# Fifteen residual-stream tiles transposed through the sync engine's DMA queue, with the low parts made two blocks after the joins

## The chip, the cores and the metric

The kernel runs on one core of a Trainium2 chip. The metric is device time in microseconds (us) of one launch. The core has TensorE (PE in the profile, with its weight loads as PEld), VectorE (DVE), ScalarE (ACT), GpSimd (POOL) and SyncE (SP), each with its own instruction stream; they wait for one another on semaphores.

## The reference, cut to what matters

A residual stream `x` of 256 tokens by 2048 features goes through six layers. Two hybrid layers (an mLSTM and a gated linear recurrence) come first, then a final RMS norm, then four layers of kinds A, B, C, A (gMLP, forgetting attention, differential attention, gMLP), each with a memory attention beside it.

```python
def hybrid_layer(x, ...):                      # twice
    u = rms_norm(x, norm_g)
    p = u @ w_in
    ...
    return x + jnp.concatenate([y_a, y_b], axis=-1) @ w_out

def second_block(x, mem, ...):
    for i in range(4):
        h = rms_norm_2(x, norm_g[i])
        z = h @ w_in
        ...
        branch = jnp.concatenate([mix_out, mem_out], axis=-1) * jax.nn.silu(gate)
        x = x + branch @ w_out[i]
```

Everything is float32. At every boundary between two layers (five of them) the rows of `x`, tokens on the partitions, have to become the transposed operand of the next layer's input projection, features on the partitions.

## The kernel before

**Blocks.** All weights are streamed. The unit is a *block*: 256 rows by 512 columns of a weight matrix (512 KB). SP loads it into one of four ring buffers (`weights_raw`, line 751), ACT rounds it to its high part (`weights_hi`, line 933), DVE subtracts to get the low part (`weights_lo`, line 1249), and PE multiplies activations and weights as high*high, high*low and low*high (lines 1697 to 1699): 12 matmuls of 128x512 a block. Eight blocks make a chunk of 512 output columns. Activations are kept transposed as pairs `u_hi`/`u_lo` (input projections) and `y_hi`/`y_lo` (output projections), 16 tiles of 128 features each.

**One list for all engines.** `make_plan` writes a list of slots. A slot holds at most one block and, behind it, *pieces* of other work. Every engine walks the same list in the same order and does its own share. In the slot of block n, ACT and DVE first split block n + 3, and ACT may do so when PE has finished block n - 1; SP may load block n when DVE has split block n - 4. So an engine that waits in a piece holds up the splits behind it.

**Two ways to transpose a tile of 512 features.** `tp`: PE does 8 transposes of 128x128 into the PSUM bank `tr`, ACT writes the high part with the gain (4 instructions, line 1030), DVE the low part (4 instructions). `xbar`: an `apart` piece on ACT separates the 16-bit halves of the numbers (2 instructions, line 992); a `turn` piece ISSUE = 8 slots on makes SP issue one DMA transpose (line 756); a `join` piece JOIN = 5 slots on makes ACT wait for the landing, put the halves together again (2 instructions, line 999) and write the high part (4 instructions with a gain by tile, line 1013), and in the same slot DVE writes the low part. SP runs ahead of the other engines in the list, which is why its piece has the larger slot number. Before the change, 18 tiles go by `xbar`, all of them outputs of a mixer (source `o`).

**The end of a layer.** The output projection has four chunks. The first two are interleaved (`pair`, ends 6 and 8). Counting its blocks from 0, the chunks for the residual columns 0 to 3 end at slots 14, 16, 24 and 32, and block 32 is the first of the next layer. At slot o where chunk j ends, DVE adds the accumulator to `x` (`ox`, line 1555) behind its split of block o + 3; then ACT squares and sums it (`sq`, line 974); at slot o + 1 stands the tile's transpose, before the change always `tp`. The next layer's chunks read tile j in blocks 2j and 2j + 1 (slots 32 + 2j and 33 + 2j). The gain of the norm goes in with the tile; the row factor is applied to the outputs.

**Between the first block and the second** the final norm is written over `x` by `fnorm` pieces on DVE at slots 34 to 37, each followed by another `sq` on ACT.

**Buffers.** `APART` names for each buffer where the halves and the turned halves lie in the work area. `apart` waits until DVE has made the low part of the tile that used the same buffer before.

Of the kernel before, what the change touches and what calls it, by code (L numbers as in the profile page):

```python
# [52 lines left out]
NPAR = 224  # L53
# [78 lines left out]
EMPTIED = {"hn": "hn_out", "vt": "vt_out", "cq": "cq_x", "cx": "cx_x", "mv": "mv_out", "to": "to_out",  # L132
           "gt": "gt_out", "zb": "zb_out", "ge": "ge_x", "ox": "ox_out"}

ISSUE, JOIN = 8, 5

# [96 lines left out]
def make_plan():  # L235
    pl = Plan()
# [8 lines left out]
        pl.piece(slot + ISSUE, "turn", at=q, buf=buf)  # L245
        return q

    def xbar(slot, src, ready, dst, kt0, gain, buf):

        q = apart(slot, src, ready, buf)  # L250
        return pl.piece(slot + JOIN, "join", dst=dst, kt0=kt0, gain=gain, at=q, buf=buf)

    def tiles(pieces, signal="tp_lo", where=(0, 2, 4, 6)):
        if signal == "tp_lo":
# [28 lines left out]
    xt = []  # L283
# [15 lines left out]
    for l in range(2):  # L299
# [68 lines left out]
        xt = []  # L368
        oxs = pl.pair(*((("w_out", l, CH * j, D), "tok", "y", "ox", dict(j=j, store=False)) for j in range(2)),
                      (6, 8), need=tiles(lr, "yb_lo"))  # L370
        for j in range(4):
            if j >= 2:
                ox = pl.chunk(("w_out", l, CH * j, D), "tok", "y", "ox", j=j, store=False)
                oxs.append((ox, pl.here()))
            ox, o = oxs[j]
            pl.piece(o, "sq", j=j, ready=("ox_out", ox))
            xt.append(tp(o + 1, "x%d" % j, ("ox_out", ox), "u", 4 * j,
                         ("par2", FGN + 4 * j, 1) if l else ("par", NPAR + NG + 4 * j, 1)))


    pl.piece(h0 + 12, "load_fg")
# [6 lines left out]
    for i in range(4):  # L388
# [45 lines left out]
        if kind == "A":  # L434
            pl.piece(base + 3, "wst_in", a=i // 3)
            pl.piece(base + 20, "wst", a=i // 3, r=0)
            pl.piece(base + 21, "wst", a=i // 3, r=1)
            for j in range(3):
                pl.chunk(w_in + (MIXW + CH * j, 0), "tok", "u", "ge", to=("vg", j), need=need)
                pl.piece(pl.here() + 1, "lst", a=i // 3, j=j)  # L440
                need = None
            pl.piece(base + 3 + 4 * (i == 0), "rs", dst="x", times="f" if i == 0 else None)
            for j in range(3):
                pl.piece(pl.here() + 2 + 2 * j, "ln", a=i // 3, j=j)
            queries(col_mq, 4, ("par2", MQ + i, "mem"), "qt")
            gate(3)
            tm = attention("mem", 3, pl.here() - NB + 4)
            ts = []
            for grp in range(3):
                pl.chunk(w_in + (CH * grp, 0), "tok", "u", "ge", to=("ug", grp))  # L450
                gate(grp)
                sv = pl.piece(pl.here() + 1, "sv", grp=grp)
                ts.append(tp(pl.here() + 4, "o", ("sv_out", sv), "y", 8, None) if grp == 2 else
                          xbar(pl.here() + 4, "o", ("sv_out", sv), "y", 4 * grp, None, "a"))
        else:
            queries(col_mq, 4, ("par2", MQ + i, "mem"), "qt", need=need)
            pl.piece(base + 3, "rs", dst="x")
            gate(3)
            tm = attention("mem", 3, pl.here() - NB + 4)
            if kind == "B":  # L460
                pl.piece(base + 6, "rxd")
                pl.piece(base + 7, "rx")
                pl.piece(base + 6, "gates_w", cols=MH, weights=("b_w_in_2", 0, 3 * MIXW))
                g = pl.piece(base + 9, "gates_mm", xt=xt[3])
                pl.piece(base + 12, "gates_in", g=g, l=2, two=False)
                gate_rows(base + 13, False)
                pl.piece(base + 21, "gates_col", g=g, two=False)
                pl.piece(base + 21, "spread", l=2)
            ts = []
            sub, gq, gk = (4, BQ, BK) if kind == "B" else (8, CQ, CK)  # L470
            for grp in range(3):
                queries(CH * grp, sub, ("par2", gq, kind), "qt")
                queries(MIXW + CH * grp, sub, ("par2", gk), "kt")
                pl.chunk(w_in + (2 * MIXW + CH * grp, 0), "tok", "u", "vt", rs="x", store=None)
                h = pl.here()
                gate(grp)

                if kind == "B" and grp:
                    pl.piece(h - 4, "spread_in", grp=grp)
                ts.append(attention(kind, grp, h - 3 if kind == "B" else h - 4))  # L480
# [6 lines left out]
        for j in range(4):  # L487
            if j >= 2:
                ox = pl.chunk(("w_out_2", i, CH * j, 0), "tok", "y", "ox", j=j, store=i == 3)
                oxs.append((ox, pl.here()))  # L490
            ox, o = oxs[j]
            if i < 3:
                pl.piece(o, "sq", j=j, ready=("ox_out", ox))
                xt.append(tp(o + 1, "x%d" % j, ("ox_out", ox), "u", 4 * j,
                             ("par2", NG2 + 16 * (i + 1) + 4 * j, 1)))
    return pl.close()


# [20 lines left out]
def program(nc, A, out):  # L519
    pl = make_plan()  # L520
    V, SC_E, T, G = nc.vector, nc.scalar, nc.tensor, nc.gpsimd
    with ExitStack() as ctx:
# [38 lines left out]
        def view(t, at, *dims):  # L561
# [4 lines left out]
            if len(dims) == 3:  # L566
# [67 lines left out]
        DECAY = sb("lru_decay", [P, 2, 16])  # L634

        APART = {"u0": (W, 8464, 9488), "u1": (W, 10512, 11536), "q": (W, 4612, 12560), "m": (W, 10512, 11536),
                 "a": (W, 6656, 7680), "b": (QKB, 0, 1024)}

        def halves(buf):
            t, a, _ = APART[buf]  # L640
# [119 lines left out]
        def _(pool):  # L760
# [53 lines left out]
            for n in range(pl.here()):  # L814
                for p in pl.at[n]:
# [72 lines left out]
                    elif k == "wst_in":  # L888

                        wait(pool, "ox_out", p.last.get("ox"))  # L890
                        pool.dma_start(WS, A["a_w_s_2"][p.a].rearrange("h t s -> t h s")).then_inc(sem("ws_in"), 16)
                        wait(pool, "fn_out", 4)
                        pool.dma_start(BSR[0:MH], A["a_b_s_2"][p.a]).then_inc(sem("ws_in"), 16)
                    elif k == "cb":
                        pool.wait_ge(sem("tb_st"), 16)
                        if p.n == 0:
                            wait(pool, "rs_hr", p.last["rs"])
                            bias_in(0)
                        if p.n + 1 < MH:

                            if p.n:
                                pool.wait_ge(sem("cb_out"), p.n)
                            bias_in(p.n + 1)

                        wait(pool, "lg_l", p.last.get("lg"))
                        pool.wait_ge(sem("bt_in%d" % (p.n % 2)), 16 * (P // TBC) * (p.n // 2 + 1))
                        b, bm = BT[p.n % 2], BM[p.n % 2]
                        G.tensor_tensor(bm[:, 0:128], b[:, 128:256], CST[:, C_BLK:C_BLK + 128], ALU.add)
                        G.tensor_tensor(bm[:, 128:384], b, CST[:, C_BLK + 128:C_BLK + 384], ALU.add).then_inc(sem("cb_out"), 1)  # L909
# [13 lines left out]
        def _(act):  # L923
# [27 lines left out]
            for n in range(pl.here()):  # L951
# [6 lines left out]
                for p in pl.at[n]:  # L958
# [20 lines left out]
                    elif k == "apart":  # L979
# [5 lines left out]
                            act.wait_ge(sem("kv_st"), 16 * 8)  # L985
                            act.wait_ge(sem("tb_st"), 16)
                        else:
                            wait(act, "jn_lo", last.get(("join", p.buf)))
                        for t in range(2):
                            src = (XT[:, t] if p.src == "xt" else O[:, t] if p.src == "o" else  # L990
                                   X[:, t, CH * int(p.src[1]):CH * int(p.src[1]) + CH])
# [241 lines left out]
        def _(dve):  # L1233
# [22 lines left out]
            for n in range(pl.here()):  # L1256
# [6 lines left out]
                for p in pl.at[n]:  # L1263
# [37 lines left out]
                    elif k == "tp":  # L1301
                        hi, lo = ACTS[p.dst]
                        for j in range(4):
# [9 lines left out]
                                i = stt(w, src, param(p.gain, j), h, ALU.mult, ALU.subtract)  # L1313
                            if j % 2:
                                i.then_inc(sem("tp_lo"), 1)
                    elif k == "join":
                        hi, lo = ACTS[p.dst]
                        x = joined(p.buf)
                        for h in range(2):
# [239 lines left out]
                    elif k == "fnorm":  # L1559
                        dve.wait_ge(sem("fg_in"), 16)  # L1560
                        wait(dve, "rs_hr", last["rs"])
                        wait(dve, "tp_pe", last["tp"])
                        cs = slice(CH * p.j, CH * p.j + CH)
                        for t in range(2):
                            i = stt(X[:, t, cs], X[:, t, cs], RSTD["f"][:, t:t + 1], FG[:, cs], ALU.mult, ALU.mult)
# [369 lines left out]
```

## Time and profile before

| | us |
|---|---|
| median of 3 runs | 3285.38 (3285.24 to 3286.81) |
| the profiled execution, its own time | 3287.08 |
| its span, first to last instruction | 3285.3 |
| PE busy in the span | 3274.6 |
| DVE busy | 2085.7 |
| ACT busy | 1748.3 |
| mean granted TensorE clock | 0.999 |

The profile's page shows busy time by engine, the chain of work that ended last, the costliest groups of instructions, and the DMA issues; the trace behind it answers for any stretch. "Granted clock" is the share of full speed that the throttle gave TensorE. Rows are shown further down.

### The profile page before, as it was taken

What the parts mean: (1) busy time and instruction counts of PE and PEld (TensorE: products, weight loads), DVE (VectorE), ACT (ScalarE), POOL (GpSimd) and SP (SyncE); (2) the same over time, 40 slices, a digit from 0 to 9 for tenths busy, and PEclk for the clock granted to TensorE, in tenths of its full rate; (3) what the DMA queues carried; (4) which work ended last, traced back from release to release, by engine and by line L of the source; (5) the groups of instructions that cost most, each with busy time, mean ns of one, the idle gap of its engine ahead of it and who ended that gap; (6) DMA issues with size and microseconds to landing.
All of it is one profiled execution on the core that took longest, in us unless ns stands there. A gap on an engine that the chain in (4) does not pass through costs nothing.

```text
span 3285.3 us, 39697 instructions
## 1 busy us (share of the span) xinstructions
PE 3274.6 (100%) x15310; PEld 2728.1 (83%) x15310; DVE 2085.7 (63%) x2843; ACT 1748.3 (53%) x2322; POOL 173.9 (5%) x241
## 2 busy tenths in 40 slices
PE   9999999999999999999999999999999999999999
PEld 7888888888888888888888888888888888888887
DVE  6557655756757755657667665665565677757564
ACT  5554555546654455546655564455544555545563
POOL 2000000000000000000000000000000322200000
PEclk9999999999999999999999999999999999999999
DMA  8665666565565566565567665566656566665565
GB/s 273 211 200 172 207 190 188 192 191 175 182 185 179 187 198 194 185 200 174 184 197 223 186 209 181 170 178 187 193 181 190 168 181 180 193 207 186 183 199 173
DMA packets 352060, 626.77 MB, mean 191 GB/s; under 512 B 58428, under 2 KB 60804, under 8 KB 351488
## 3 DMA queue, kind: packets, MB, share of 16 engines
q1 hardware_dynamic: 339248, 590.49, 58.1%
q0 software_dynamic: 10336, 27.45, 2.7%
q10 hardware_dynamic: 2288, 6.30, 0.5%
q8 instruction: 121, 1.98, 0.3%
q14 instruction: 67, 0.55, 0.1%
HBM read 608.10 MB, written 6.62 MB: 187 GB/s over the span
## 4 chain that ended last, share of the span: by engine, by line
PE 98%; DVE 1%; DMA 0%; ACT 0%; issue 0%; SPq 0%; ACTq 0%
PE acc L1697 30%; PE acc L1699 30%; PE acc L1698 30%; PE tr L1784 1%; PE nm L1887 1%; PE tr L1766 1%; PE tr L1697 0%; PE tr L1699 0%; PE tr L1875 0%; PE tr L1698 0%; PE sc L1861 0%; DMA weights_raw<-in_w_mem_kv_dram 0%; PE sc L1852 0%; DVE weights_lo L1249 0%; PE tr L1887 0%; PE sc L1866 0%
## 5 line engine op out<-in xcount | busy, mean ns | idle before, releaser
L1249 DVE TENSOR_TENSOR weights_lo<-weights_raw,weights_hi 128x1024 fp32r<-128x1024 f32 x1103 | 1343.9, 1230 | 922.7 <-ACT weights_hi L933 918.7
L933 ACT ACTIVATE weights_hi<-weights_raw 128x1024 fp32r<-128x1024 f32 x1103 | 1160.5, 1058 | 1079.0 <-PE acc L1699 1034.0
L1697 PE MATMUL acc<-weights_hi,u_hi 128*128 128x512 f32 x3136 | 1238.2, 395 | 0.0
L1699 PE MATMUL acc<-weights_hi,u_lo 128*128 128x512 f32 x3136 | 1222.8, 390 | 0.0
L1698 PE MATMUL acc<-weights_lo,u_hi 128*128 128x512 f32 x3136 | 1221.6, 390 | 0.0
L1697 PEld LDWEIGHTS acc<-weights_hi,u_hi 128*128 128x128 f32 x3136 | 589.2, 188 | 123.8 <-issue 4.3
L1699 PEld LDWEIGHTS acc<-weights_hi,u_lo 128*128 128x128 f32 x3136 | 588.9, 188 | 123.6
L1698 PEld LDWEIGHTS acc<-weights_lo,u_hi 128*128 128x128 f32 x3136 | 589.4, 188 | 119.1
L1697 PE MATMUL acc<-weights_hi,y_hi 128*128 128x512 f32 x1280 | 502.6, 393 | 1.3 <-DVE y_lo L1253 1.2
L1699 PE MATMUL acc<-weights_hi,y_lo 128*128 128x512 f32 x1280 | 498.7, 390 | 0.0
L1698 PE MATMUL acc<-weights_lo,y_hi 128*128 128x512 f32 x1280 | 498.2, 389 | 0.0
L1697 PEld LDWEIGHTS acc<-weights_hi,y_hi 128*128 128x128 f32 x1280 | 240.4, 188 | 51.8 <-DVE y_lo L1253 2.2
L1699 PEld LDWEIGHTS acc<-weights_hi,y_lo 128*128 128x128 f32 x1280 | 240.3, 188 | 50.2
L1698 PEld LDWEIGHTS acc<-weights_lo,y_hi 128*128 128x128 f32 x1280 | 240.5, 188 | 48.2
L812 POOL TENSOR_TENSOR smalls<-smalls 128x8 f32<-128x8 f32 (+3 forms) x39 | 59.3, 1520 | 1693.9 <-DVE smalls L1333 585.6
L1253 DVE SCALAR_TENSOR_TENSOR work<-work,params_one 128x256 f32<-128x256 f32 x192 | 80.2, 479 | 1.1
L1253 DVE SCALAR_TENSOR_TENSOR work<-work 128x512 f32<-128x512 f32 (+4 forms) x85 | 71.4, 852 | 7.4 <-ACT work L1212 5.6
L974 ACT ACTIVATE work<-x_rows 128x512 f32<-128x512 f32 x64 | 40.5, 633 | 54.7 <-DVE x_rows L1555 51.1
L1202 ACT ACTIVATE work<-tr 128x384 f32<-128x384 f32 (+1 forms) x40 | 21.3, 533 | 87.0 <-PE tr L1875 87.0
L1253 DVE SCALAR_TENSOR_TENSOR work<-work,smalls 128x512 f32<-128x512 f32 (+1 forms) x96 | 59.8, 664 | 1.2
L944 ACT ACTIVATE work<-tr,params_one 128x256 f32<-128x256 f32 x64 | 25.1, 476 | 48.6 <-PE tr L1699 48.6
L801 POOL DMA_DIRECT2D work<-bias_scratch x96 | 46.4, 491 | 4.2 <-POOL work L909 4.2
(279 smaller groups left out, 1931.3 us busy)
## 6 DMA issues: line engine op xcount, KB each, us to landing
weights_raw<-in_w_in_dram SPq DMA_DIRECT2D x384, 512.0 KB, 3.7
weights_raw<-in_w_out_dram SPq DMA_DIRECT2D x256, 512.0 KB, 4.4
weights_raw<-in_a_w_in_dram SPq DMA_DIRECT2D x176, 512.0 KB, 4.2
weights_raw<-in_b_w_in_dram SPq DMA_DIRECT2D x112, 512.0 KB, 3.7
weights_raw<-in_c_w_in_dram SPq DMA_DIRECT2D x112, 512.0 KB, 4.3
weights_raw<-in_w_mem_kv_dram SPq DMA_DIRECT2D x63, 512.0 KB, 4.8
kv_scratch<-work ACTq DMA_DIRECT2D x8, 512.0 KB, 5.4
qk_tiles<-in_w_a_dram POOLq DMA_DIRECT2D x8, 512.0 KB, 4.4
```

The lines of the kernel that those rows point to most:

```text
L801: pool.dma_start(BT[h % 2][TBC * a:TBC * a + TBC], bass.AP(tensor=tbd.tensor, offset=h * TBC * 384 + P - 1 - TBC * a, ap=[[383, TBC], [1, ...
L812: G.tensor_tensor(dst, src, MH_[:, 0:src.shape[1]], ALU.pow).then_inc(sem(gives), 1)
L933: SC_E.activation(WH[:, b % RING], RAW[:, b % RING], ACT.Copy).then_inc(sem("hi_done"), 1)
L974: i = SC_E.activation(JK, X[:, t, CH * p.j:CH * p.j + CH], ACT.Square, accum_out=SSQ[:, 4 * t + p.j:4 * t + p.j + 1])
L1249: V.tensor_tensor(WL[:, b % RING], RAW[:, b % RING], WH[:, b % RING].bitcast(F32), ALU.subtract).then_inc(sem("lo_done"), 1)
L1253: return V.scalar_tensor_tensor(out=dst, in0=a, scalar=scalar, in1=b, op0=op0, op1=op1)
L1697: T.matmul(dst, hi_l, hi_r, start=start, stop=False, **kw)
L1698: T.matmul(dst, hi_l, lo_r, start=False, stop=False, **kw)
L1699: return T.matmul(dst, lo_l, hi_r, start=False, stop=stop, **kw)
L1766: m = T.transpose(TR[:, j // 2, (j % 2) * 256 + t * P:(j % 2) * 256 + t * P + P], XT[:, t, j * P:j * P + P], ID)
L1784: m = T.transpose(TR[:, j // 2, (j % 2) * 256 + t * P:(j % 2) * 256 + t * P + P], src[:, t, j * P:j * P + P], ID)
L1887: m = T.matmul(dst[:, P * t:P * t + P], PTB[:, P * blk:P * blk + P], vv[:, kt, P * p.j:P * p.j + P], start=e == 0, stop=e == len(terms) - 1)
```

## The change

Three edits. (1) At the five boundaries, tiles 0, 1 and 2 of `x` go by `xbar` instead of `tp` (15 tiles); tile 3 stays on PE. They use the buffers `u0`, `u1`, `u0`, which were declared before. Tile 2 is joined 4 slots after its `apart` instead of 5. Counted from the output projection's first block: `apart` at slots 15, 17, 25; `turn` at 23, 25, 33; `join` at 20, 22, 29; low parts at 22, 24, 31. (2) The low part of every `xbar` tile, the old 18 too, becomes a piece `low` of its own, LOW = 2 slots behind its join. (3) What follows from these: a waiting `apart` and the load of the gMLP's weights wait for `low`; `fnorm` waits for the last `apart`; the first mixer tile of kind A gets a buffer `a0`.

```diff
-ISSUE, JOIN = 8, 5
+ISSUE, JOIN, LOW = 8, 5, 2
...
-    def xbar(slot, src, ready, dst, kt0, gain, buf):
+    def xbar(slot, src, ready, dst, kt0, gain, buf, join=JOIN):
 
         q = apart(slot, src, ready, buf)
-        return pl.piece(slot + JOIN, "join", dst=dst, kt0=kt0, gain=gain, at=q, buf=buf)
+        p = pl.piece(slot + join, "join", dst=dst, kt0=kt0, gain=gain, at=q, buf=buf)
+        pl.piece(slot + join + LOW, "low", at=p, buf=buf)
+        return p
...
-            xt.append(tp(o + 1, "x%d" % j, ("ox_out", ox), "u", 4 * j,
-                         ("par2", FGN + 4 * j, 1) if l else ("par", NPAR + NG + 4 * j, 1)))
+            gain = ("par2", FGN + 4 * j, 1) if l else ("par", NPAR + NG + 4 * j, 1)
+            xt.append(tp(o + 1, "x3", ("ox_out", ox), "u", 12, gain) if j == 3 else
+                      xbar(o + 1, "x%d" % j, ("ox_out", ox), "u", 4 * j, gain, "u%d" % (j % 2), 4 if j == 2 else JOIN))
...
-                          xbar(pl.here() + 4, "o", ("sv_out", sv), "y", 4 * grp, None, "a"))
+                          xbar(pl.here() + 4, "o", ("sv_out", sv), "y", 4 * grp, None, "a" if grp else "a0"))
...
-                xt.append(tp(o + 1, "x%d" % j, ("ox_out", ox), "u", 4 * j,
-                             ("par2", NG2 + 16 * (i + 1) + 4 * j, 1)))
+                gain = ("par2", NG2 + 16 * (i + 1) + 4 * j, 1)
+                xt.append(tp(o + 1, "x3", ("ox_out", ox), "u", 12, gain) if j == 3 else
+                          xbar(o + 1, "x%d" % j, ("ox_out", ox), "u", 4 * j, gain, "u%d" % (j % 2), 4 if j == 2 else JOIN))
...
-                 "a": (W, 6656, 7680), "b": (QKB, 0, 1024)}
+                 "a": (W, 6656, 7680), "a0": (W, 8704, 5632), "b": (QKB, 0, 1024)}
...
                         wait(pool, "ox_out", p.last.get("ox"))
+                        wait(pool, "jn_lo", p.last.get("low"))
...
-                            wait(act, "jn_lo", last.get(("join", p.buf)))
+                            wait(act, "jn_lo", last.get(("low", p.buf)))
...
-                    elif k == "join":
+                    elif k == "low":
+                        p = p.at
...
                         wait(dve, "tp_pe", last["tp"])
+                        wait(dve, "half_in", last["apart"])
```

## Rows read from the trace of the kernel before

**Rows 1.** The page: busy us (share of the span), instructions, by engine.

```profile
PE 3274.6 (100%) x15310; PEld 2728.1 (83%) x15310; DVE 2085.7 (63%) x2843; ACT 1748.3 (53%) x2322; POOL 173.9 (5%) x241
PE 98%; DVE 1%; DMA 0%; ACT 0%; issue 0%; SPq 0%; ACTq 0%
```

**Rows 2.** The chain that ended last, first boundary: start us, us, what.

```profile
906.58 0.87 PE tr L1784 x8
912.92 0.87 PE tr L1784 x8
935.60 0.88 PE tr L1784 x8
```

**Rows 3.** Timeline of ACT, first boundary: start, us, instruction, idle before it.

```profile
901.23 1.06 ACT L933 ACTIVATE weights_hi<-weights_raw 128x1024 fp32r<-128x1024 f32 x1 [1.66 <-PE acc L1699]
904.78 0.63 ACT L974 ACTIVATE work<-x_rows 128x512 f32<-128x512 f32 x1 [2.49 <-DVE x_rows L1555]
...
906.17 1.04 ACT L933 ACTIVATE weights_hi<-weights_raw 128x1024 fp32r<-128x1024 f32 x1
907.12 1.57 ACT L1030 ACTIVATE u_hi<-tr,params_one 128x256 fp32r<-128x256 f32 x4
```

**Rows 4.** Timeline of DVE, first boundary.

```profile
902.33 1.23 DVE L1249 TENSOR_TENSOR weights_lo<-weights_raw,weights_hi 128x1024 fp32r<-128x1024 f32 x1 [1.50 <-ACT weights_hi L933]
903.47 1.28 DVE L1555 TENSOR_TENSOR x_rows<-x_rows,acc 128x512 f32<-128x512 f32 x2
...
917.58 2.35 DVE L1249 TENSOR_TENSOR weights_lo<-weights_raw,weights_hi 128x1024 fp32r<-128x1024 f32 x2
```

**Rows 5.** Timeline of ACT, a mixer tile that already goes by DMA.

```profile
385.34 2.00 ACT L992 ACTIVATE work<-work 128x1024 uint16<-128x1024 uint16 x2
...
397.80 2.57 ACT L999 ACTIVATE work<-work 128x1024 uint16<-128x1024 uint16 x2
400.40 1.71 ACT L1013 ACTIVATE y_hi<-work,params_one 128x256 fp32r<-128x256 f32 x4
402.01 1.99 ACT L933 ACTIVATE weights_hi<-weights_raw 128x1024 fp32r<-128x1024 f32 x2
```

**Rows 6.** Timeline of DVE, the low part of the same tile.

```profile
401.34 1.68 DVE L1253 SCALAR_TENSOR_TENSOR y_lo<-work,params_one,y_hi 128x256 fp32r<-128x256 f32 x4 [2.19 <-ACT y_hi L1013]
```

**Rows 7.** DMA transposes of line 756: all 18, then those issued near 1878.8 and 3104.6.

```profile
L756 SPq DMA_TRANSPOSE work<-work x12: 3316/4517/4933, 390.0 to 3165.3; - x12
...
DMA to landing us min/median/max: 5.4/6.7/8.3
...
DMA to landing us min/median/max: 6.2/6.2/6.2
...
DMA to landing us min/median/max: 5.4/5.4/5.4
```

**Rows 8.** Weight loads of line 751, all of them: issue to landing.

```profile
DMA to landing us min/median/max: 3.3/4.2/9.8
```

**Rows 9.** Timeline near 2610 us (kind C), PE, DVE and ACT.

```profile
2620.37 0.52 PE L1875 MATMUL tr<-constants_sb,work 128*128 128x128 f32 x3 [1.71 <-DVE work L1253]
...
2612.08 1.43 DVE L1325 TENSOR_TENSOR y_lo<-qk_tiles,y_hi 128x256 fp32r<-128x256 f32 x4 [1.73 <-ACT y_hi L1008]
2613.43 0.55 DVE L1592 TENSOR_TENSOR work<-sc,work 128x384 f32<-128x384 f32 x1
...
2614.66 0.40 ACT L1195 ACTIVATE work<-work,smalls 128x128 f32<-128x128 f32 x1 [1.14 <-DVE smalls L1595]
```

**Rows 10.** Windows: length, busy by engine, then granted clock, DMA share, GB/s.

```profile
2620.00:2622.00 2.00, 1.63 (x11) 1.14 (x11) 1.36 (x2) 1.07 (x2) 2.00 (x6) 0.74 0.74 206
2622.00:2624.00 2.00, 2.00 (x6) 1.41 (x5) 1.56 (x4) 1.88 (x5) 0.39 (x1) 0.50 0.90 277
2624.00:2626.00 2.00, 2.00 (x9) 1.62 (x9) 1.97 (x4) 0.63 (x4) 1.31 (x3) 0.91 0.54 201
```

**Rows 11.** Waits of PE, all of the span: waiter, releaser: us in total, times, longest.

```profile
PE tr L1875 <- DVE work L1253: 1.7, 1, 1.7
```

## The prediction

> **What bounds the kernel now.** I read the page first: PE is busy all of the span and the chain that ended last lies on it [rows 1]. So only work that leaves PE's stream, or a wait put into it, can move the end; ACT and DVE have room on average. But the average says little here. Both walk the same list as PE, three blocks ahead, and a piece that takes them longer than that lead stops PE. So I then read one boundary in the chain and in the timelines of ACT and DVE. The reader is to see there that the transposes stand in the chain back to back with matmuls, that a block takes 2.72 us ((22.68 - 0.87) / 8 between the second and third [rows 2]), and where ACT idles on DVE.
>
> **What leaves PE.** Eight transposes of a tile cost PE 0.87 us [rows 2]. Fifteen tiles: 13.05 us, all on the path. This is the whole direct gain; 2.61 us a boundary.
>
> **What ACT gets for it.** A `tp` tile costs ACT 1.57 us [rows 3]. An `xbar` tile costs 2.00 for `apart`, 2.57 for the halves and 1.71 for the high part; run in sequence, about 1.9 + 2.6 + 1.6 = 6.1 us [rows 5]. That is 4.5 us more a tile, 68 us in all, on an engine with 1537 us free. It costs nothing by itself; what counts is where it stands. DVE's share stays as it was, four instructions in 1.68 us [rows 6]. SP's queue gets 15 issues of about 4.5 us, each with a load queued behind it; a load lands after 4.2 us [rows 7, 8]. A load may be issued three blocks before ACT's split of it, so one such delay is covered, and the turns of tiles 0 and 1 stand two loads apart. I put this at 0; without that cover each would show as an idle ACT ahead of a split. The new GpSimd wait and that of `fnorm` are for pieces at least two slots back: 0.
>
> **A boundary, step by step.** t is us after the start of block 14, which is 901.14, 0.09 before the first split [rows 3]. An ACT split takes 0.95 in a row of them and 1.06 to its signal, a DVE split 1.13 and 1.23, `ox` 1.28, `sq` 1.39 (904.78 to 906.17) [rows 3, 4]. Blocks now start every 2.72 us with nothing between: block 16 at 5.44, block 33 at 51.68, if nothing stalls.
>
> - Slot 15: ACT splits block 18 at 5.0 and does the first `apart` to 7.9. Slot 16: split 19; DVE's split and `ox` end at 11.4; ACT waits for that, squares to 12.8, splits 20, does the second `apart` to 15.7.
> - Splits 21 to 23 end at 18.5. The first transpose was issued at 10.6 and lands before; the join takes ACT to 22.7. Splits 24 and 25 to 24.6; the second transpose (issued 18.4) has just landed; join to 28.9.
> - Splits 26 and 27 to 30.8. At slot 24 ACT again waits for DVE's split and `ox` (33.5), squares to 34.9, splits 28, and does the third `apart` to 37.8. Split 29 starts at 37.8 instead of 32.7: ACT is 5.1 us behind, and PE still has each block about 0.7 us before it needs it. So far no stall.
> - DVE ends split 29 at 40.1, SP issues load 33 and at 40.55 the third transpose. ACT makes splits 30 to 32 and stands from 42.5 in the join of slot 29. With a landing of 6.2 us that is until 46.8; it ends the join at 51.0 and split 33 at 52.1. DVE ends 33 at 53.3. **PE starts block 33 at 53.54 instead of 51.68: 1.86 us.**
> - DVE goes on with split 34, the new `low` piece, split 35, and only then the last `ox`: 58.35. PE ends block 33 at 56.26 and needs that result for the transposes of tile 3: **another 2.1 us.** They end at 59.25. After that PE has its lead again.
>
> Before, with three more `tp` and no stall, the same arithmetic puts the start of block 34 at 57.88 (20 x 2.72 + 4 x 0.87), and it gives `sq` and `ox` of that trace to 0.1 us. So a boundary costs **+1.37 us: 2.61 gained, 3.98 stalled.** The landing is what I had to choose: the 18 transposes land in 5.4 to 8.3 us, median 6.7; the two issued into a queue as quiet as this one show 6.2 and 5.4 [rows 7]. I take 6.2. At 5.4 a boundary costs +0.5, at 6.7 about +2.4, at 8.3 +5.6.
>
> **The clock.** Where PE idled 1.71 us in this trace [rows 9], the granted clock then fell to its lower level, 0.50 (1.2 of 2.4 GHz), and was full again within two windows: 2 x (0.26 + 0.50 + 0.09) = 1.70 us lost [rows 10]. The stalls here are as long as that one. The drop after the first would fall mostly into the wait before the second, which hides it; one after the second would cost 1.7. From both sides 0 and 1.7 a boundary; I take 0.5, because half-speed matmuls in the first also shorten the second wait to under the 1.7 that has a drop to show.
>
> **The low parts.** DVE waited 1.73 us inside a join near 2612 and its logits came after it [rows 9]. With the low part two slots later they start 1.73 + 1.43 = 3.2 us earlier, but ACT only gains the 1.14 us it waited for them, and the low part's 1.43 us now stands ahead of the instruction that PE waits for. I work that out as a wait of 0.7 us instead of 1.71, and no clock drop: 1.0 + 1.7 = 2.7 us gained. Bounds: 0, and 1.71 + 0.2 + 1.7 = 3.6; it could lose up to 1.4 if ACT gains nothing. PE has one such wait in the span [rows 11], so I give the other 17 joins nothing.
>
> **Sum.** 5 x (1.37 + 0.5) - 2.7 = +6.7 us. The joins' landing can go up more than it can go down, so I round up by 1: +7.7, that is 3287.1 + 7.7 = 3294.8 against the profiled execution's own time. The median of the runs shown lies 1.7 below that execution, so a median of **3293**.
>
> **What the skill says.** The Trainium skill, "VectorE: DVE Perf Modes", section "Rules for kernel authors", would have 128x128 transposes on TensorE where the result may go to PSUM, and the crossbar DMA otherwise. By that rule the change is wrong from the start; rows say that PE's 0.87 us a tile is real and on the path, so the rule alone does not decide.
>
> **The rivals.** (a) *Everything stays hidden*: ACT does not fall behind as summed, the third join starts early enough, no stall. Then 5 x -2.61 - 2.7 = -15.8: 3269.6. The point that decides is the start of the third join: at 46.8 by my sum; 1.4 us sooner breaks even, 4.0 sooner (42.8) hides all. For it speaks that an undelayed ACT would be there at 41.9; against it that the earliest landing on record gains only 0.8, and that ACT's wait for `ox`, 2.49 us, is in the trace already [rows 3]. 0.20. (b) *Small stalls*: landings of 5.4 and a clock that never drops: 5 x 0.5 - 2.7, about 0: 3285. 0.12. (c) *A transpose lands as fast as a load*, 4.2 us [rows 8]: the same walk gives -0.7 a boundary, -6.1 in all: 3279. All 18 rows speak against it. 0.05, nearly all within 0.2%. Beside it stands the Trainium skill, "Advanced Engine Details and Errata", section "X-Bar Transpose (TRN2)", which has transposing DMAs as fast as regular ones; the trace disagrees, 6.7 us against 4.2. (d) *Late landings*: 8.3 us, because three transposes in 30 us share the queue with loads: 5 x 5.6 - 2.7 = +25: 3310. 0.08. (e) The forecast, with landings of 5.8 to 6.8 and zero to one clock drop: 3288 to 3300, 0.55, of which 0.45 is over 0.2%.
>
> **Numbers.** 0.2% (6.6 us) is about what a measurement of this kernel can tell from no change. Slower: 0.45 + 0.08 = 0.53. Faster: 0.20, case (a) alone. Within: 0.12 + 0.05 + 0.10 = 0.27. The forecast is 3293. The range reaches down over (c) and (b) into (a), where some stalls remain, to 3275, and up to 3304, short of (d). The forecast's own range is 3288 to 3300.
>
> **What would show it.** PE's waits: at each boundary one of 1 to 3 us ahead of block 33, released by `weights_lo`, and one of about 2 us ahead of the transposes of tile 3, released by `ox`. In ACT's timeline the third join (line 999) starts some 46 us after the start of block 14, released by the DMA transpose. The count of line 1784's transposes falls by 120. Near 2620 PE waits under 1 us and the clock stays full. I am wrong if ACT reaches the third join with the data there and under 2 us behind, if PE's waits at the boundaries sum to under 13 us, or if weight loads behind the first two turns stop ACT by themselves.

## The result and the profile after

| | before | after |
|---|---|---|
| median, us | 3285.73 (8 runs, 3285.24 to 3287.66) | 3295.81 (8 runs, 3294.29 to 3297.82) |
| profiled execution, its own time | 3287.08 | 3296.09 |
| its span | 3285.3 | 3294.2 |
| PE busy | 3274.6 | 3268.8 |
| PE idle (span less busy) | 10.7 | 25.4 |

The ratio is 1.003 [1.002, 1.004]: 10.1 us slower. The forecast was 3293 in 3275 to 3304, most likely slower.

The page of after, as in [rows 1]:

```profile
PE 3268.8 (99%) x15190; PEld 2718.5 (83%) x15190; DVE 2080.3 (63%) x2843; ACT 1812.0 (55%) x2382; POOL 173.7 (5%) x241
```

120 PE instructions are gone, but PE's busy time fell by 5.8 us only, not by 13.05, and its idle time rose by 14.7. Together that is the 8.9 us by which the span is longer. PE's waits say where the idle time stands (columns as in [rows 11]; L1704 is the matmul of a block, L1791 the `tp` transposes, L1882 the transposes near 2620; lines of this kernel stand 4 to 7 lower than before):

```profile
PE tr L1791 <- DVE x_rows L1561: 8.7, 5, 2.1
PE acc L1704 <- DVE weights_lo L1254: 6.8, 5, 1.9
PE nm L1761 <- DMA constants_sb<-in_consts_dram: 2.8, 1, 2.8
PE tr L1882 <- DVE work L1258: 1.7, 1, 1.7
```

The first two are new: five waits for a split, five for the last `ox`, one of each at every boundary, 15.5 us. The third is the start-up wait, the fourth is that of [rows 11], as long as before.

The first boundary on PE (timeline; in brackets the idle time before and its releaser):

```profile
953.84 0.47 PE L1704 MATMUL acc<-weights_hi,u_hi 128*128 128x512 f32 x1 [1.45 <-DVE weights_lo L1254]
...
958.88 1.41 PE L1791 MATMUL tr<-constants_sb,x_rows 128*128 128x128 f32 x7 [2.08 <-DVE x_rows L1561]
```

The first wait stands ahead of block 33, the second ahead of tile 3's transposes. In the same stretch on ACT, where block 14 starts at 900.68, so that t = time - 900.68:

```profile
936.93 1.99 ACT L997 ACTIVATE work<-x_rows 128x1024 uint16<-128x1024 uint16 x2
938.83 2.94 ACT L938 ACTIVATE weights_hi<-weights_raw 128x1024 fp32r<-128x1024 f32 x3
942.17 1.06 ACT L938 ACTIVATE weights_hi<-weights_raw 128x1024 fp32r<-128x1024 f32 x1 [0.40 <-DMA weights_raw<-in_w_in_dram]
947.16 2.58 ACT L1004 ACTIVATE work<-work 128x1024 uint16<-128x1024 uint16 x2 [3.93 <-DMA work<-work]
949.77 1.71 ACT L1018 ACTIVATE u_hi<-work,params_one 128x256 fp32r<-128x256 f32 x4
```

Third `apart`, splits 29 to 32, then 3.93 us idle in the join, until the DMA transpose has landed. No split could be made in that time, since 33 stands behind the join in the list. DVE hung on it:

```profile
952.47 2.36 DVE L1254 TENSOR_TENSOR weights_lo<-weights_raw,weights_hi 128x1024 fp32r<-128x1024 f32 x2 [7.93 <-ACT weights_hi L938]
954.75 1.67 DVE L1258 SCALAR_TENSOR_TENSOR u_lo<-work,params_one,u_hi 128x256 fp32r<-128x256 f32 x4
956.33 1.21 DVE L1254 TENSOR_TENSOR weights_lo<-weights_raw,weights_hi 128x1024 fp32r<-128x1024 f32 x1
957.47 1.27 DVE L1561 TENSOR_TENSOR x_rows<-x_rows,acc 128x512 f32<-128x512 f32 x2
```

The order is splits 33 and 34, the low part, split 35, `ox`. PE's second wait is the 5 us of work between split 33 and the result that it needs. SP's timeline has the issues (the transposes of the first, second and third tile):

```profile
911.29 3.58 SPq L760 DMA_TRANSPOSE work<-work  x1
...
919.05 4.64 SPq L760 DMA_TRANSPOSE work<-work  x1
...
941.58 3.48 SPq L760 DMA_TRANSPOSE work<-work  x1
```

and all 33 transposes of the kernel, as in [rows 7], land after:

```profile
DMA to landing us min/median/max: 5.3/5.6/8.5
```

The clock behind the second wait (windows, columns as in [rows 10]), then that of the third boundary:

```profile
958.00:960.00 2.00, 1.11 (x7) 1.15 (x8) 0.74 (x2) 1.20 (x3) 0.00 (x0) 0.81 0.62 170
960.00:962.00 2.00, 2.00 (x7) 1.63 (x6) 0.77 (x1) 2.00 (x6) 0.00 (x0) 0.50 0.37 136
962.00:964.00 2.00, 2.00 (x9) 1.63 (x8) 2.00 (x6) 1.60 (x3) 0.00 (x0) 0.84 0.25 23
...
2068.00:2070.00 2.00, 0.28 (x2) 0.00 (x0) 2.00 (x3) 0.00 (x0) 0.00 (x0) 1.00 0.74 282
2070.00:2072.00 2.00, 1.68 (x12) 1.57 (x13) 0.18 (x1) 1.76 (x5) 0.00 (x0) 1.00 0.78 237
```

At the first boundary the granted clock fell to 0.50, which is 1.2 of 2.4 GHz, and 2 x (0.19 + 0.50 + 0.16) = 1.70 us were lost. Four of the five boundaries show such a fall, each of 1.70. The third does not, though PE stood idle for 1.7 of the 2 us at 2068. At the first, second and fifth the fall stands behind the second wait. At the fourth it stands behind the first:

```profile
2504.00:2506.00 2.00, 1.34 (x5) 1.15 (x6) 2.00 (x4) 1.16 (x2) 0.00 (x0) 0.87 0.30 25
2506.00:2508.00 2.00, 2.00 (x7) 1.54 (x6) 2.00 (x5) 0.00 (x0) 0.00 (x0) 0.50 0.83 300
2508.00:2510.00 2.00, 1.53 (x7) 0.94 (x6) 1.56 (x3) 0.40 (x1) 0.00 (x0) 0.78 0.80 216
```

The first wait there was the longest of the five (1.94 us in PE's list), and the second is 0.47 instead of 2.04 to 2.08. Block 33 and tile 3's transposes start 5.05 us apart, as at the other four boundaries, so the slow matmuls only filled what would have been waiting.

**What PE's busy time is made of.** 13.05 us of transposes gone; four falls of the clock at boundaries, and the one of [rows 10] near 2620 not there in this execution: +3 x 1.70 = +5.1; sum -7.95. Measured -5.8. Of the remaining 2.1 us, 1.6 are in the ten waits: the modelled end of the matmul ahead of a wait counts as busy. The gap from the last start ahead of a wait to the first behind it, less 0.227 for a matmul, gives 17.1 us over the ten waits where the list has 15.5. The last 0.5 is not accounted for.

### The profile page after: what moved, and what is told of

It is laid out like the page before. It is cut to its first block, busy times and chain, and to the rows that moved or that the text cites. A ratio compares the mean times of both kernels' runs of the same rounds, so it can differ in the third digit from the quotient of the medians.

```text
span 3294.2 us, 39535 instructions
## 1 busy us (share of the span) xinstructions
PE 3268.8 (99%) x15190; PEld 2718.5 (83%) x15190; DVE 2080.3 (63%) x2843; ACT 1812.0 (55%) x2382; POOL 173.7 (5%) x241
## 4 chain that ended last, share of the span: by engine, by line
PE 94%; DVE 2%; ACT 2%; DMA 1%; issue 1%; SPq 0%; ACTq 0%
PE acc L1704 29%; PE acc L1706 29%; PE acc L1705 29%; DVE weights_lo L1254 1%; PE tr L1791 1%; ACT weights_hi L938 1%; DMA work<-work 1%; PE nm L1894 1%; PE tr L1773 1%; PE tr L1704 0%; PE tr L1706 0%; PE tr L1705 0%; PE tr L1882 0%; DVE x_rows L1561 0%; PE sc L1868 0%
## 5 line engine op out<-in xcount | busy, mean ns | idle before, releaser
L1704 PE MATMUL acc<-weights_hi,u_hi 128*128 128x512 f32 x3136 | 1240.4, 396 | 6.8 <-DVE weights_lo L1254 6.8
L1704 PEld LDWEIGHTS acc<-weights_hi,u_hi 128*128 128x128 f32 x3136 | 590.3, 188 | 132.6 <-issue 12.7
L1704 PE MATMUL acc<-weights_hi,y_hi 128*128 128x512 f32 x1280 | 501.3, 392 | 0.4 <-DVE y_lo L1258 0.3
L1704 PEld LDWEIGHTS acc<-weights_hi,y_hi 128*128 128x128 f32 x1280 | 240.3, 188 | 51.6 <-DVE y_lo L1258 1.3
L1004 ACT ACTIVATE work<-work 128x1024 uint16<-128x1024 uint16 x54 | 69.4, 1352 | 22.1 <-DMA work<-work 22.1
```

The costliest lines, as they stand in the source:

```text
L1004: i = SC_E.activation(to, turned(p.buf)[:, 8 * t:8 * t + 8].rearrange("p (s f) k -> p s f k", s=2), ACT.Copy)
L1704: T.matmul(dst, hi_l, hi_r, start=start, stop=False, **kw)
```

## The experiments

Medians are of 11 runs where not said otherwise, each with the kernel before timed on the same chip (3285.5 to 3285.7). The ratio is to before.

**1. The third join one slot later.** The place of the join is the suspected cause; if the landing alone stops ACT, the 3.93 us have to go. The low part stays two slots behind its join, so it moves by a slot as well.

```diff
- "u%d" % (j % 2), 4 if j == 2 else JOIN)
+ "u%d" % (j % 2), JOIN)
```

> The third tile joined 5 slots after its apart instead of 4, all else as in the changed kernel. Theory (ACT reaches the third join before its data is there and stands in it with split 33 behind it): split 33 now goes ahead of the wait. The same walk, with the 5.5 us that the third transposes took to land in the changed kernel, gives block 33 no wait, about 0.6 us ahead of tile 3's transposes, and -2.1 us a boundary against the kernel before: some -10 us, 3275 us, no clock drop at a boundary. Rival 1 (ACT is simply overloaded by 4.5 us a tile, wherever the join stands): the wait moves to the next block, the time stays at 3293 to 3297. Rival 2 (the new DMA traffic slows loads or matmuls): waits on weight loads appear, time above 3290.

3277.93 (3276.66 to 3279.89), 0.9976 [0.9967, 0.9985]: 17.9 us under the changed kernel. ACT's timeline at the first boundary:

```profile
945.92 1.06 ACT L938 ACTIVATE weights_hi<-weights_raw 128x1024 fp32r<-128x1024 f32 x1 [2.14 <-DMA weights_raw<-in_w_in_dram]
947.76 2.58 ACT L1004 ACTIVATE work<-work 128x1024 uint16<-128x1024 uint16 x2 [0.78 <-DMA work<-work]
```

Split 33 now stands ahead of the join, and PE has it in time. PE's waits at the boundaries fall from 15.5 to 3.8, all of them for `ox`; the one for a split in the list stands at 11.58 us, near the start of the kernel:

```profile
PE tr L1791 <- DVE x_rows L1561: 3.8, 5, 1.6
...
PE acc L1704 <- DVE weights_lo L1254: 0.5, 1, 0.5
```

Split 33 itself waits 2.14 us for its weights here, whose load stands just ahead of the third transpose in SP's queue and goes out when DVE has split block 29.

Waits shorter by 11.7 us and no fall of the clock at a boundary (6.8) make 18.5; the profiled execution took 18.65 less. The time is 2.9 above the 3275 expected: that had 0.6 us for each wait for `ox`, and at the fourth boundary it is 1.60. Two things moved here, and the experiment does not separate them: DVE now makes the low part at 956.55, behind `ox` at 955.35, and not ahead of it, which by the low part's length is up to 1.6 us of each second wait. The end of the waits for splits is the join's alone.

**2. `sq` one slot later.** This tells apart whether the backlog of ACT matters. ACT waits in `sq` for DVE's `ox`, 2.49, 2.49 and 2.67 us for the first three tiles of the first boundary in the changed kernel; a slot later it should be there.

```diff
- pl.piece(o, "sq", j=j, ready=("ox_out", ox))
+ pl.piece(o + 1, "sq", j=j, ready=("ox_out", ox))
```

> The sum of squares of each residual tile stands one slot later, where its apart or tp stands; the rest as in the changed kernel. Theory: ACT's backlog comes in part from waiting for ox twice with a split behind it that it could have made; the split goes ahead of the wait, 0.95 us less backlog at each of the two, so the third transpose is issued about 2 us sooner. The walk gives -1.5 us a boundary, about 3278 us, and the third join starts under 45 us after the start of block 14. Rival (the backlog is the sum of ACT's work, order does not matter): the third join starts at 46 us as before, time 3293 to 3297.

3279.88 (3279.36 to 3282.42), 0.9983 [0.9974, 0.9991]. No wait of PE for a split is left, but all five for `ox` are:

```profile
PE tr L1791 <- DVE x_rows L1561: 6.8, 5, 1.8
```

The third transpose was issued at 939.24 and the join started at 944.82; with block 14 at 900.81 that is t = 38.4 and 44.0, each 2.5 us sooner than in the changed kernel. ACT's three waits for `ox` fell to nothing, 1.26 and 1.32 us. So 2.5 us of the chain are ACT's wait for `ox`.

**3. Both.** The diffs of 1 and 2 together.

> The third tile joined 5 slots after its apart, and the sums of squares one slot later: both changes that helped alone. Theory: ACT then has neither a load-bearing split behind the join's wait nor the full backlog; the walk gives no wait of PE at any boundary, -2.6 us each (the 24 transposes' 2.6 us a boundary, 13.05 in all): 3272 to 3274 us. Rival (the gains are the same slack counted twice): 3276 to 3278, like the first alone, with waits of PE for ox left.

3271.81 (5 runs, 3271.32 to 3274.0), 0.9959 [0.9947, 0.9972]. No wait of PE is left at any boundary, and the join finds its data landed (ACT, first boundary; no bracket, so no idle time):

```profile
945.49 2.57 ACT L1004 ACTIVATE work<-work 128x1024 uint16<-128x1024 uint16 x2
```

PE's saving arrives here: 3287.08 - 13.05 = 3274.0, less the 1.7 of the clock near 2620, which stayed full, is 3272.3. The profiled run took 3271.36; the last microsecond is not accounted for.

**4. The third join one slot sooner.** The same size moved the other way.

```diff
- 4 if j == 2 else JOIN
+ 3 if j == 2 else JOIN
```

> The third tile joined 3 slots after its apart, low part 2 slots after; the rest as in the changed kernel. Theory: ACT now stands in the join with split 32 behind it; the landing has not moved, so blocks 32 and 33 are both late by more: the walk gives 1.1 us a boundary more than the changed kernel: about 3301 us (3297 to 3305, by clock drops). Rival (the earlier join lets its work be done earlier, and 3296 came from elsewhere): same as the changed kernel or faster.

3301.42 (5 runs, 3299.75 to 3304.99), 1.0051 [1.0038, 1.0063].

```profile
946.83 2.57 ACT L1004 ACTIVATE work<-work 128x1024 uint16<-128x1024 uint16 x2 [5.37 <-DMA work<-work]
```

ACT stands 5.37 us in the join and leaves it at nearly the same moment as in the changed kernel, now with split 32 behind it too. PE's waits for splits grew from 6.8 to 19.4, of which 19.0 at the boundaries, one at each; those for `ox` fell from 8.7 to 0.5, since PE, held longer, comes to tile 3 when `ox` is nearly done. Together that is 4.0 more; the profiled execution took 3.7 more.

```profile
PE acc L1704 <- DVE weights_lo L1254: 19.4, 6, 4.2
```

So with the third join 3, 4 and 5 slots behind its `apart` the time is 3301.4, 3295.8 and 3277.9. The step from 4 to 5 is three times that from 3 to 4. The low part moved with the join each time, and at 5 it stands behind `ox`.

**5. Low parts in the slot of their join.** This undoes the second edit alone.

```diff
- ISSUE, JOIN, LOW = 8, 5, 2
+ ISSUE, JOIN, LOW = 8, 5, 0
```

> Low parts of all joined tiles back in the slot of their join (LOW = 0), the rest as in the changed kernel. Theory: DVE's low part then does not stand between splits 34 and 35 and ahead of the last ox, so the second wait of PE at each boundary shrinks from 2.2 us to about 0.6, while block 33 is still late by 1.1: -0.9 us a boundary against the kernel before, about 3281 us, up to 3288 if the clock still drops after the first wait. Rival (delaying the low part helped, by keeping DVE from waiting in the join): slower than the changed kernel, above 3297.

3283.25 (3282.69 to 3284.51), 0.9992 [0.9984, 1.0001], no fall of the clock in the profile. The low part goes from between splits 34 and 35 to ahead of 33, where DVE was idle, so that PE waits for `ox` less than a third as long:

```profile
PE acc L1704 <- DVE weights_lo L1254: 5.8, 5, 1.6
...
PE tr L1791 <- DVE x_rows L1561: 2.4, 5, 0.5
```

15.5 us of waits became 8.2, and the four falls of the clock went too (6.8). Together that is 14.1; the profiled execution took 12.9 less. So nearly half of the new waits came from the second edit. The falls of the clock went with them; in this profile no wait at a boundary is longer than 1.64.

**6. Low parts alone.** The second edit with buffer `a0`, and all 20 `x` tiles on PE as before.

```diff
- tp(o + 1, "x3", ...) if j == 3 else xbar(o + 1, "x%d" % j, ...)
+ tp(o + 1, "x%d" % j, ("ox_out", ox), "u", 4 * j, gain)
```

> Only the low pieces, two slots behind the joins of the 18 mixer tiles, and buffer a0; all residual tiles go over PE as before. Theory: no effect at the boundaries; near 2620 us PE still waits about 1.7 us since the low part of 1.9 us stands ahead of what PE waits for. 3284 to 3286 us. Rival (the late low parts cost at the old joins too, 18 of them): 3288 or more. Rival (they gain by freeing DVE): 3282 or less.

3285.78 (3285.2 to 3287.99), 1.0001 [0.9992, 1.001]: nothing. The wait near 2620 is still there:

```profile
2621.27 0.52 PE L1882 MATMUL tr<-constants_sb,work 128*128 128x128 f32 x3 [1.88 <-DVE work L1258]
```

1.88 us against 1.71 [rows 9], and the clock fell behind it as before. What stands ahead of it is told below, with the term that it refutes.

**7. Two tiles by DMA, the third on PE.**

```diff
- tp(o + 1, "x3", ...) if j == 3 else xbar(...)
+ tp(o + 1, "x%d" % j, ...) if j >= 2 else xbar(...)
```

> Only tiles 0 and 1 of each boundary go by DMA (10 tiles); tile 2 and 3 over PE; the rest as in the changed kernel. Theory: the first two tiles give ACT its backlog, but a stall needs the third join; 1.74 us a boundary gained and 0.85 lost in a wait near block 26 (ACT's tp work behind the backlog): -0.9 us each, about 3281 us. If the first two tiles cost nothing at all: 3277. Rival (the new transposes hurt by themselves, by traffic or SP's queue): 3288 or more.

3283.18 (3282.74 to 3285.88), 0.9994 [0.9985, 1.0003]. Two us above what was expected. 0.85 us a boundary had been put in for a split near block 26. There is no such wait, but one for `ox` of tile 2:

```profile
PE tr L1791 <- DVE x_rows L1561: 6.3, 5, 2.5
```

At four boundaries it is 0.95 to 0.98 us (at the first, ahead of the transposes at 933.86), at the second 2.46: there the second tile's transpose, issued at 1676.0, took 7.68 us to land, and ACT waited 1.40 us in its join. The ten tiles free 8.7 us and the waits take 6.3 back; that makes 3284.7. The clock fell near 2620 as before, and once more behind the wait of 2.46 (0.66, 0.50 and 0.99 in the windows from 1692, 1.70 us), which makes 3286.4. The profiled execution took 3285.88.

**8. The third tile alone by DMA, joined after 4 slots.** If the backlog from the first two tiles makes the stall, it must be gone.

```diff
- tp(o + 1, "x3", ...) if j == 3 else xbar(...)
+ tp(o + 1, "x%d" % j, ...) if j != 2 else xbar(...)
```

> Only tile 2 of each boundary goes by DMA, joined after 4 slots; tiles 0, 1 and 3 over PE. Theory: without the backlog of two joins ACT comes to the third join about 1 us behind instead of 5, so block 33 has no wait, or one under 0.5; what is left is DVE's low part ahead of the last ox, under 1 us. -0.3 us a boundary, 3284 us, no clock drops. Rival (the third join stalls by itself, 4 slots being too few for the landing): waits of PE for a split at each boundary as in the changed kernel, 3290 or more.

3289.1 (3287.52 to 3292.31), 1.0012 [1.0003, 1.0021]. **A miss**: 3284 was expected. There is no wait for a split, as the backlog would have it, but that for `ox` stayed:

```profile
PE tr L1791 <- DVE x_rows L1561: 5.8, 5, 2.1
...
948.11 2.57 ACT L1004 ACTIVATE work<-work 128x1024 uint16<-128x1024 uint16 x2 [2.85 <-DMA work<-work]
```

Block 14 starts at 901.49 here, so split 29 starts at t = 36.9 instead of 38.15, on a PE that is 1.74 us later by its two more `tp`: 3.0 of ACT's lateness came from the first two tiles, and that is why no split is late. The rest is the third tile's own wait for `ox`, its `sq` and its `apart`. The transpose goes out 2.74 us after ACT starts split 29, as in the changed kernel (2.75) and in experiments 2 and 4 (2.75), because its `turn` stands behind a load that waits until DVE has split block 29. It was issued at t = 39.6, 1.3 sooner than in the changed kernel, but landed 6.97 us later instead of 5.56, so that the join starts at t = 46.6 all the same. At the five boundaries, in the order of the program, the landings were 6.97, 6.09, 5.97, 5.56 and 5.49, and the waits 2.2, 1.4, 1.3, 0.9 and 0.8 us: they fall together. Behind the join, the chain of join, splits 33 and 34, low part, split 35 and `ox` is 11.6 us long. Whether the later `sq` of experiment 2 or the later join of experiment 1 would help here was not run. The saving of 4.35 is smaller than the waits, 6.6 by their starts; less the 1.7 of the clock near 2620, which stayed full, that makes 3287.6 against 3287.84 in the profiled run. The other timed runs lie up to 4.5 above it. Their granted clock says that TensorE was slowed more in them: the four runs with 1.000 took 3287.5 to 3289.0, the seven with 0.999 took 3288.4 to 3292.3. Where it fell no profile shows.

**9. Tile 3's transposes one slot later** to give `ox` time.

```diff
- tp(o + 1, "x3", ...)
+ tp(o + 2, "x3", ...)
```

> Tile 3's transposes on PE one block later (slot 34 instead of 33), the rest as in the changed kernel. Theory: PE's second wait, 2.2 us for the last ox, is covered by block 34, which has its split; the first wait (1.1 to 1.9) stays. -1.4 us a boundary against the kernel before: 3279 us if the clock no longer drops at the boundaries, up to 3287 if the first wait alone brings a drop each time. Rival (the second wait only moves to block 35): 3290 or more.

3282.74 (3281.15 to 3283.84), 0.9991 [0.9982, 1.0]. All waits for `ox` are gone and those for splits stay:

```profile
PE acc L1704 <- DVE weights_lo L1254: 8.3, 8, 1.7
```

8.7 us less waiting on tile 3, 1.5 more on splits, and four falls of the clock fewer (6.8) make 14.0; the profiled execution took 13.95 less. It needed neither a faster landing nor an earlier join.

**10. The best of both.** Experiment 3, and for the tile of the memory attention in kind C the low part three slots behind the join instead of two, behind the piece that PE waits for.

```diff
- pl.piece(slot + join + LOW, "low", at=p, buf=buf)
+ pl.piece(slot + join + low, "low", at=p, buf=buf)
...
+ low=3 if kind == "C" and mode == "mem" else LOW
```

> As the kernel with join 5 and later squares, and in kind C the low part of the memory attention's tile three slots behind its join instead of two. Theory: near 2610 us DVE then makes what PE waits for before the low part, PE's wait of 1.65 to 1.9 us there goes, and with it the chance of a clock drop (1.7 us): 1.7 to 3.4 us faster than the kernel without it, 3269 to 3272 us. Rival: DVE is held by GpSimd's bias addition there, and the wait only shrinks by the 0.8 us that this leaves: less than 1 us faster.

3270.21 (5 runs, 3269.81 to 3270.42), 0.9953 [0.994, 0.9967]. This beats the kernel before by 15.4 us and the changed one by 25.6. On DVE the order is now the right one:

```profile
2606.79 0.75 DVE L1258 SCALAR_TENSOR_TENSOR work<-work,smalls 128x128 f32<-128x128 f32 x2
2607.46 1.22 DVE L1254 TENSOR_TENSOR weights_lo<-weights_raw,weights_hi 128x1024 fp32r<-128x1024 f32 x1
2608.59 1.43 DVE L1331 TENSOR_TENSOR y_lo<-qk_tiles,y_hi 128x256 fp32r<-128x256 f32 x4
```

and PE's wait at that place is gone. It is 1.6 us below experiment 3, at the low end of what was expected, and the wait that it removed was 1.7; the intervals of the two ratios overlap.

## Why the prediction came out as it did

**What leaves PE: right.** 15 tiles at 0.87 us. Experiment 3, where nothing waits, shows the 13.05 us arrive.

**The walk of ACT and DVE: right, to 0.5 us.** In t: split 29 starts at 38.15 (37.8 by the walk), the third transpose is issued at 40.9 (40.55), the third join starts at 46.5 (46.8), `ox` ends at 58.1 (58.35). The waits for a split and for `ox` stand where they were put, with the releasers named. Experiments 2 and 3 confirm the backlog, 4 the place of the join.

**The size of the stalls: a little too large.** 3.98 us a boundary were predicted, 17.1 / 5 = 3.4 measured. The landing of the third transpose was 5.56, 5.51, 6.01, 6.07 and 5.47 us at the five boundaries where I took 6.2. At the first boundary ACT was 0.35 later than summed, so that the join began only 0.3 sooner. The first waits are 1.61, 1.13, 1.62, 2.09 and 1.10 (1.86 predicted), the second 2.24, 2.22, 2.20, 0.68 and 2.24 (2.1 predicted).

**The clock: right in kind, mis-sized.** 0.5 a boundary was put in and 4 x 1.70 / 5 = 1.36 measured. The argument that a fall behind the first wait is hidden in the second held at the fourth boundary, where the second wait shrank to 0.68; at three others the fall came behind the second wait, where nothing hides it. The two errors cancel: 3.4 + 1.36 = 4.8 a boundary against 3.98 + 0.5 = 4.5.

**The low parts near 2620: the step that failed.** I had the logits start 3.2 us sooner and PE's wait shrink from 1.71 to 0.7. It stayed 1.65. DVE in the changed kernel:

```profile
2619.60 0.56 DVE L1599 TENSOR_TENSOR work<-sc,work 128x384 f32<-128x384 f32 x1 [1.15 <-POOL work L914]
...
2625.37 1.96 DVE L1331 TENSOR_TENSOR y_lo<-qk_tiles,y_hi 128x256 fp32r<-128x256 f32 x4
2627.25 0.16 DVE L1608 RECIPROCAL smalls<-smalls 128x4 f32<-128x4 f32 x1
2627.45 0.22 DVE L1258 SCALAR_TENSOR_TENSOR smalls<-smalls 128x2 f32<-128x2 f32 x1
2627.71 0.74 DVE L1258 SCALAR_TENSOR_TENSOR work<-work,smalls 128x128 f32<-128x128 f32 x2
```

The logits, free of the join, waited 1.15 us for GpSimd's addition of the bias, which the walk had left out. The low part then stood ahead of the instruction that PE waits for and took 1.96 us instead of 1.43. Experiment 6 shows the edit alone at zero, experiment 10 the wait gone once that order is turned round. Of the 2.7 us, 1.7 came in the profile after all, since the clock did not fall there; in experiment 6 it did, so this is not the edit's doing.

**The sum and the rounding.** By the terms: 5 x (1.37 + 0.5) - 2.7 = 6.7, rounded up to 7.7; measured against the profiled execution 9.0. With the measured sizes it is 5 x (-2.61 + 3.4 + 1.36) - 1.7 = 9.05. The upward rounding, given for later landings, was right by luck: the landings were earlier.

**The step from the profiled execution to the median: 1.7 us counted twice.** The sum has a gain of 1.7 for the clock that does not fall near 2620, and then 1.7 is taken off again because the median of before lies that much below its profiled execution. But that is the same fall. Of the 69 executions of the kernel before that were timed beside the experiments, the 56 with a granted clock of 1.000 took 3284.9 to 3286.1 and the 13 with 0.999 took 3286.7 to 3287.7, so the median has no fall to win back. Counted once, the same terms give a median of 3294.7, against 3295.81 measured. The rivals' times are 1.7 too low for the same reason.

**The rivals.** Everything hidden (3269.6, or 3271.3 with the fall counted once) did not happen, but experiment 3 shows what it takes: the later `sq` and the later join, 3271.8. An ACT that never waits for `ox` does not bring the join to 41.9 either: experiment 2 had it at 44.0, as soon as the transpose had landed. Small stalls (3285): the landings came near 5.4 as it had them, but its clock that never falls did not hold. Late landings (8.3): the maximum of 8.5 us exists, but not at a third join. A transpose that lands as fast as a load is refuted by 33 transposes with a minimum of 5.3 us against a median of 4.2 for weight loads. The Trainium skill, "Advanced Engine Details and Errata", section "X-Bar Transpose (TRN2)", has transposing DMAs as fast as regular ones; by the time from issue to landing that is not borne out here.

**What of the skill's rule on TensorE.** "VectorE: DVE Perf Modes", section "Rules for kernel authors", would have left the tiles on PE. The changed kernel agrees with it, experiments 3 and 10 do not: where PE is the bound and the joins stand late enough, the 15 tiles by DMA are worth 13 us.

## What to carry to other kernels

In engines that walk one list in order, a wait in a piece costs what stands behind it, not what it carries: one slot's shift of one join, with its low part, was worth 18 us here, and one of a transpose or of a square 13 to 16. For work moved to a DMA, work out the time of its landing from its *issue*, including what its issuing queue waits for first, and put the consumer behind it and behind the splits that the bound engine needs next. Ask of each instruction put "later" whether it now stands ahead of one that someone waits for.

## What the runs showed of the hardware

- **The clock does not fall behind each wait of a given length.** By the idle times in PE's list, waits of 1.94 to 2.08 us in the changed kernel drew a fall at four boundaries and one of 2.04 at the third drew none. In experiments 1, 2, 5, 8 and 9 the longest waits at boundaries are 1.6 to 2.1 us, and their profiles show no fall. In experiment 7 one of 2.46 drew one. In experiment 4 waits of 3.5 to 4.2 drew a fall at four boundaries, and one of 3.72 at the first drew none:

```profile
950.00:952.00 2.00, 0.00 (x0) 0.00 (x0) 0.00 (x0) 2.00 (x5) 0.00 (x0) 1.00 0.00 0
952.00:954.00 2.00, 0.52 (x2) 0.48 (x3) 1.89 (x2) 2.00 (x4) 0.00 (x0) 1.00 0.00 0
954.00:956.00 2.00, 2.00 (x10) 1.63 (x9) 2.00 (x6) 0.93 (x1) 0.00 (x0) 1.00 0.72 193
```

  Near 2620 the waits of 1.71, 1.78 and 1.88 (before, experiments 7 and 6) drew one, and the eight of 1.53 to 1.66 in the other kernels none. A fall lost 1.70 us of full clock, the last one in experiment 4 twice that. What decides was not found.
- **A DMA transpose holds SP's queue for 3.2 to 4.9 us** in the changed kernel, where a load took 0.37 (median), and the loads behind it are issued that much later. No wait of PE came from that: its five waits for a split all stand at block 33, behind the third join, and none behind the first two turns.
- **The landing of a transpose of one and the same size moves between 5.3 and 8.5 us.** Experiment 8, with one transpose a boundary instead of three, had the longest landing of a third tile, 6.97. What sets it was not found.
- **DVE was slower where GpSimd computed beside it.** The same low part took 1.96 us at 2625.37 in the changed kernel and 1.43 at 2608.59 in experiment 10. The first of its four instructions alone took 0.95 us, the other three 0.41 each, and beside the first ran an addition on GpSimd that itself took 1.73 instead of the 0.72 of its like at 2618.75:

```profile
2624.31 1.73 POOL L914 TENSOR_TENSOR work<-work,constants_sb 128x256 f32<-128x256 f32 x1
```

  In experiment 10 GpSimd only issued DMAs beside the low part (its addition ended at 2606.73), and no instruction was longer than 0.42. The splits agree: in the changed kernel the 1087 beside which no GpSimd computation ran took at most 1.23 us, while the 16 that shared more than 0.3 us with one had a median of 1.76 and took up to 2.17. By these rows GpSimd's work on the bias is part of the price near 2620; no experiment took it away.
